# Output tail of a two-block network: the last square summed by TensorE, the output products shared with GpSimd, the stores reordered

## The diff under test

Three things are changed, all in the last stage. TensorE takes the last square of tile 1 (job 15) straight from ScalarE's result: it sums the accumulated squares of the other seven chunks, then adds the four columns of the last square into the same bank, and VectorE's `add(15)` is gone. Some output products are GpSimd's: chunks 5, 6 and 7 of tile 0, and 6 and 7 of tile 1. VectorE does its five of tile 0 ahead of `residual(15)`. The stores go in a fixed new order.

```diff
+        OUT_POOL = ((5, 6, 7), (6, 7))
+        OUT_DVE = [[c for c in range(KC) if c not in pooled] for pooled in OUT_POOL]
+        OUT_ORDER = ((0, 1, 5, 2, 3, 6, 4, 7), (0, 1, 2, 6, 3, 4, 7, 5))
+
+        def oout_scale(eng, ti, chunks, signal):
+            eng.wait_ge(xo_scaled, XO0 + 14 + 2 * ti)
             for c in chunks:
-                dve.tensor_tensor(norm6.x(c, ti), norm6.x(c, ti), norm6.rs[:, ti, :], ALU.mult).then_inc(norm_sems["ready"], 1)
+                eng.tensor_tensor(norm6.x(c, ti), norm6.x(c, ti), norm6.rs[:, ti, :], ALU.mult).then_inc(norm_sems[signal], 1)
+
+        def oout_pool(pool):
+            for ti in range(2):
+                norm6.wait(pool, "rstd_ready", ti + 1)
+                oout_scale(pool, ti, OUT_POOL[ti], "ready_pool")
...
-                for c in range(KC):
-                    norm6.wait_ready(sp, ti * KC + c + 1)
+                for c in OUT_ORDER[ti]:
+                    what, chunks = ("ready_pool", OUT_POOL) if c in OUT_POOL[ti] else ("ready", OUT_DVE)
+                    norm6.wait(sp, what, (len(chunks[0]) if ti else 0) + list(chunks[ti]).index(c) + 1)
                     sp.dma_start(t["out"][:, c, TN * ti:TN * ti + TN], xo[:, c, TN * ti:TN * ti + TN]).then_inc(stored, 16)
...
             add(14)
-            oout_scale(dve, 0, range(0, KC - 2))
+            norm6.wait(dve, "rstd_ready", 1)
+            oout_scale(dve, 0, OUT_DVE[0], "ready")
             residual(15)
-            oout_scale(dve, 0, range(KC - 2, KC))
-            add(15)
             norm6.dve_root(dve, 1)
-            oout_scale(dve, 1)
+            norm6.wait(dve, "rstd_ready", 2)
+            oout_scale(dve, 1, OUT_DVE[1], "ready")
...
-            norm6.pe_cols(pe, 1, 16)
+            col = bank(norm6.sum_banks[1])
+            pe.wait_ge(squares_added, oout_squares.added0 + oout_squares.FREE + 15)
+            for b in range(TN // P):
+                pe.matmul(col[:, b:b + 1], oout_squares.acc[:, 1, b * P:b * P + P], inv_d[:, 0:1], start=b == 0, stop=False,
+                          skip_group_check=True)
+            pe.wait_ge(squares_done, oout_squares.squared0 + 16)
+            for b in range(TN // P):
+                m = pe.matmul(col[:, b:b + 1], oout_squares.sq[:, 1, b * P:b * P + P], inv_d[:, 0:1], start=False, stop=b == TN // P - 1,
+                              skip_group_check=True)
+            m.then_inc(norm_sems["sq_used"], 1)
             norm6.pe_spread(pe, 1)
...
                 win_pool(pool)
+                oout_pool(pool)
```

More of the change, by code:

```diff
@@ L3356, in oout_split @@
             return {0: 2, 3: 3, 5: 4, 7: 5, 9: 6, 11: 7}.get(j)
-        def oout_scale(dve, ti, chunks=range(KC)):
-            norm6.wait(dve, "rstd_ready", ti + 1)
-            dve.wait_ge(xo_scaled, XO0 + 14 + 2 * ti)
-            for c in chunks:
-                dve.tensor_tensor(norm6.x(c, ti), norm6.x(c, ti), norm6.rs[:, ti, :], ALU.mult).then_inc(norm_sems["ready"], 1)
+        OUT_POOL = ((5, 6, 7), (6, 7))
[3 more added lines that the diff above has]
+            eng.wait_ge(xo_scaled, XO0 + 14 + 2 * ti)
+            for c in chunks:
+                eng.tensor_tensor(norm6.x(c, ti), norm6.x(c, ti), norm6.rs[:, ti, :], ALU.mult).then_inc(norm_sems[signal], 1)
[3 more added lines that the diff above has]
+                oout_scale(pool, ti, OUT_POOL[ti], "ready_pool")
         def oout_sp(sp):
```

## The program it belongs to

```python
def _rmsnorm(x, g):
    xf = x.astype(jnp.float32)
    y = xf * lax.rsqrt(jnp.mean(xf * xf, axis=-1, keepdims=True) + EPS)
    return (y * g.astype(jnp.float32)).astype(x.dtype)
...
            x_new = x + gt * _odd_out(cb, cc, cx, cg, att, ag, o_c_conv_w[i], o_w_out[i])
            ...
            x = x_new
    return _rmsnorm(x, final_norm)
```

## Where the time went without the edit

| what | value |
|---|---|
| median of 3 runs | 2017.92 us (2017.2 to 2019.26) |
| profiled execution, its time | 2016.39 us |
| profiled execution, its span | 2014.6 us |
| PE busy | 1951.1 us, 97% |
| DVE busy | 1464.9 us, 73% |
| POOL (GpSimd) busy | 332.7 us, 17% |
| chain that ended last, by engine | PE 84%, DVE 8%, ACT 4% |
| PEclk from 1995.0 to 2003.0 us | 1.00 |
| PEclk from 2003.0 to 2003.8 us | 0.88 |
| PEclk from 2003.8 us to the end | 0.50 |

### One profiled run, no edit

The page is one execution under the profiler, slowest core; times in us unless marked ns, Lnnn a source line. Parts: engine busy times, 40 slices in busy tenths (PEclk is TensorE's granted clock), DMA queues, the critical chain, the costliest instruction groups (busy, mean ns, idle before and its releaser), DMA issues.

```text
span 2014.6 us, 26668 instructions
## 1 busy us (share of the span) xinstructions
PE 1951.1 (97%) x9854; PEld 1608.3 (80%) x9854; DVE 1464.9 (73%) x2538; ACT 895.1 (44%) x1717; POOL 332.7 (17%) x282
## 2 busy tenths in 40 slices
PE   6999999999999999999999999999999999999997
PEld 4877787888887788877788888788877777888785
DVE  7378876778888988878889997674374366777744
ACT  5266553655556543332631243652252245555522
POOL 2034432333332000000300011100020012222200
PEclk9999999999999999999999999999999999999998
DMA  3276861455655555454241166233132210101312
GB/s 124 103 209 189 225 173 42 162 179 188 208 182 180 169 168 157 142 170 136 58 132 41 43 150 160 92 110 146 43 113 69 85 49 27 40 27 43 115 48 94
DMA packets 78945, 241.37 MB, mean 120 GB/s; under 512 B 9312, under 2 KB 22240, under 8 KB 74848
## 3 DMA queue, kind: packets, MB, share of 16 engines
q1 hardware_dynamic: 72096, 192.12, 29.2%
q0 software_dynamic: 4272, 38.75, 8.0%
q10 hardware_dynamic: 2448, 8.79, 1.1%
HBM read 195.63 MB, written 68.16 MB: 131 GB/s over the span
## 4 chain that ended last, share of the span: by engine, by line
PE 84%; DVE 8%; ACT 4%; issue 2%; DMA 1%; POOL 1%; SPq 0%; DVEq 0%; ACTq 0%; POOLq 0%
PE banks L178 25%; PE banks L180 25%; PE banks L179 25%; PE banks L918 3%; PE banks L901 3%; PE banks L934 1%; ACT logits L1111 1%; PE banks L936 1%; DVE wL L173 1%; PE banks L357 1%; DVE mod_junk L2104 1%; DVE logits L987 1%; DVE norm_v L339 1%; DVE x_squares_acc L240 1%; DVE xo L3362 0%
## 5 line engine op out<-in xcount | busy, mean ns | idle before, releaser
L178 PE MATMUL banks<-u2H,wH 128*128 128x512 f32 (+1 forms) x704 | 259.9, 369 | 6.6 <-POOL u2L L440 3.1
L179 PE MATMUL banks<-u2L,wH 128*128 128x512 f32 (+1 forms) x704 | 255.8, 363 | 0.0
L180 PE MATMUL banks<-u2H,wL 128*128 128x512 f32 (+1 forms) x704 | 255.6, 363 | 0.0
L173 DVE TENSOR_TENSOR wL<-raw,wH 128x1024 fp32r<-128x1024 f32 x101 | 125.6, 1244 | 63.6 <-ACT wH L168 63.4
L1142 POOL TENSOR_SCALAR logits<-logits,stat 128x256 f32<-128x256 f32 (+3 forms) x96 | 120.6, 1278 | 264.9 <-DVE stat L1017 264.8
L2508 DVE SCALAR_TENSOR_TENSOR conv_out<-conv_in,par,conv_out 128x1295 f32<-128x1295 f32 x108 | 162.7, 1565 | 0.6
L178 PEld LDWEIGHTS banks<-u2H,wH 128*128 128x128 f32 x704 | 132.9, 189 | 29.9 <-issue 6.5
L180 PEld LDWEIGHTS banks<-u2H,wL 128*128 128x128 f32 x704 | 132.8, 189 | 21.2
L179 PEld LDWEIGHTS banks<-u2L,wH 128*128 128x128 f32 x704 | 133.0, 189 | 19.9 <-issue 0.2
L168 ACT CAST wH<-raw 128x1024 fp32r<-128x1024 f32 x101 | 105.7, 1048 | 73.9 <-DMA raw<-in_wstream 71.9
L178 PE MATMUL banks<-kpH,formH 128*128 128x512 f32 x336 | 131.9, 392 | 4.8 <-DVE hm L2124 2.4
(11 more groups left out here) (428 smaller groups left out, 5130.6 us busy)
## 6 DMA issues: line engine op xcount, KB each, us to landing
raw<-in_wstream SPq DMA_DIRECT2D x101, 512.0 KB, 3.6
mod_w<-in_mod_w SPq DMA_DIRECT2D x48, 512.0 KB, 4.1
hidden_scratch<-hid SPq DMA_DIRECT2D x64, 256.0 KB, 3.7
sraw<-in_sstream SPq DMA_DIRECT2D x28, 512.0 KB, 5.9
sums_scratch<-in_sblocks POOLq DMA_DIRECT2D x12, 1024.0 KB, 11.6
kpR<-hidden_scratch SPq DMA_DIRECT2D x24, 512.0 KB, 5.3
formR<-sums_scratch SPq DMA_DIRECT2D x28, 256.0 KB, 2.7
side_sum<-side_tap POOLq DMA_DIRECT2D x11, 647.5 KB, 5.7
```

Source lines behind the costliest of these rows:

```text
L173: eng.tensor_tensor(wL[:, u % R, :], raw[:, u % R, :], wH[:, u % R, :].bitcast(F32), ALU.subtract)\
L178: first = pe.matmul(out, aH, bH, start=start, stop=False, skip_group_check=more)
L179: pe.matmul(out, aH, bL, start=False, stop=False, skip_group_check=more)
L180: return first, pe.matmul(out, aL, bH, start=False, stop=stop, skip_group_check=more)
```

## On the chip

New time over old: 1.0016, so close to no change.

Over 20 runs of each, the changed kernel took 2021.73 us (median) and the kernel before 2018.4 us: a ratio of 1.0016, 95% interval [1.0009, 1.0023]. The medians differ by 3.3 us: the changed kernel is slower, inside the forecast range and 1.1 us above the forecast 2020.6 us. The profiled execution of the changed kernel took 2022.36 us, with a span of 2020.5 us.

The account below looks back on a forecast made before the run. The prediction took a serial chain from last residual to stores as the bound. It summed +2.4 (late residual) - 1.65 (dropped add) + 2.1 (tile 1) = +2.9 us, forecasting 2020.6 us, range 2015.8 to 2022.4 us.

Parts of the forecast that it names:

- The bound: End of the kernel: a serial chain of last residual, square, sums, root, spread, copy, products and stores sets the end.
- The last residual: Tile 0: VectorE's add and five products interleave with three of GpSimd's, so the last residual starts about 2.4 us late.
- The turns: Output products: an operation with two SBUF inputs on VectorE or GpSimd waits until the other engine's has ended.
- The dropped add: Last square's sum: TensorE finishes about when ScalarE's last gain ends, so the root starts at 2000.78, not 2002.44: 1.65 us saved.
- The clock: Spread of the factor: the new factor comes 0.8 us late, which keeps the spread at the low clock.
- the side remark: Spread of the factor: starting before the granted clock falls to 0.5 is perhaps worth another 1.0 us.
- the forecast's strongest way to the other side: Tail: engines do not take turns; residual on time, root 1.65 us earlier, spread at full clock; kernel takes 2015.2 us.
- Tile 1: Last products and stores: VectorE's third product ready 4.2 us after the factor, was 1.9; six stores remain; 2.1 us lost.

## Looking back

### Why the prediction was right

**The main cause.** The changed kernel is 0.16% slower, about 3 us, because VectorE and GpSimd can't run these products side by side. Each multiplies one SBUF tile by another, and while one engine's operation runs the other's waits. That cost 2.18 us ahead of the last residual (VectorE's last gated add, `residual(15)`) and, with the fixed order of the stores, 1.92 us in tile 1; against these 4.10 us stands 1.15 us saved by the dropped add. With the products shared, four of VectorE's eleven took 1.75 to 1.78 us and four of GpSimd's five 1.71 to 1.76. When VectorE read the factor from PSUM, with GpSimd doing the same five products from SBUF, all of VectorE's took 0.67 to 0.69 us, four of GpSimd's five 1.27 to 1.29, both losses were gone, and the kernel was at 0.9994 [0.9985, 1.0002] of the one before where the change was at 1.0016 [1.0009, 1.0023]. The Trainium skill, page SBUF — State Buffer, section Who interferes with whom, says that a VectorE instruction with two SBUF inputs contends with a GpSimd instruction that reads SBUF, and that what they contend for is an exclusive lock. The traces agree: 1.78 us against 0.68, and the products of the two engines ended in turn.

**The bound.** That a serial chain sets the end was right. From the second-last residual to the end, 22.17 us became 25.12 in the profiled executions, +2.95 us against a forecast of +2.9; the medians of the runs differ by 3.3. (Added to the 2017.92 us from which it set out, the forecast's own sum gives 2020.8 and not 2020.6 us.)

**The last residual, forecast 2.4 us late.** It came 2.18 us late. It was to be late because VectorE's add and five products would alternate with three of GpSimd's. The turns were forecast from an earlier pair of subtractions, where GpSimd took 1.21 us for 256 columns against 1.29 for 512 alone; in the tail the same pattern showed, a GpSimd product every 1.7 us with one VectorE product between. With GpSimd's three products of tile 0 alone, the stretch from the residual before to the last one was still 8.50 us instead of 6.31; with them given back, it was 6.31.

**The dropped add, forecast to save 1.65 us.** It saved 1.15. The step that failed is the claim that TensorE would be done with its columns when ScalarE ends its last gain. I took that end as the bound, but TensorE needed 1.05 us for the last square's four columns, as long as it needed for the sums before, and started them only at the end of the square. ScalarE's root came 1.77 us after the square's start; it was 2.91 before, and the forecast had 1.25. With this part alone the kernel took 0.9990 [0.9982, 0.9999] of the time before: it is the one part that pays, and by the traces the others gave it back more than three times over (4.10 us against 1.15).

**The clock, forecast to keep the spread slow.** It did: 2.07 us, at a granted clock of 0.50. What was wrong is the side remark that an earlier spread would catch the full clock and win 1.0 us. In three kernels the last residual was on time and the spread began 4.0 us after it. With the last square's part alone, and with VectorE reading the factor from PSUM, it still ran at 0.50, in 2.07 us; with only two products of tile 1 shared, a program that is the same up to there, it ran at the full clock in 1.12 us. So this gain comes in some executions and not in others. It is also why the forecast's strongest way to the other side, no turns and 2015.2 us, was too low on its own terms: with the turns gone the kernel took 2015.84 us where the one before took 2017.35 in the same series, 1.5 us less and not 2.7.

**Tile 1, forecast to lose 2.1 us.** It lost 1.92. The stores were already the limit: 2.10 MB kept the DMA engines busy for 5.6 of 7.99 us in one block, so faster products could bring nothing; with VectorE reading from PSUM they were through in 3.67 instead of 4.91 us, and the stretch was again 7.99. Slower ones opened two holes. The forecast put VectorE's third product 4.2 us after the factor, with six stores still to run; it came at 4.03. With only two products of tile 1 shared this stretch stayed at 9.89 us although nothing before it was late. The larger part of the loss needed the stores' order as well as the late products: finished chunks of GpSimd waited behind VectorE chunks that the turns had delayed. With the order set to that in which products really ended, the stretch took 8.65 us, 1.26 less. The forecast had the size and the path, but did not say that another order would avoid most of it.

**Two errors that cancelled.** The saving was put 0.5 us too high, and the losses 0.4 us too high (2.4 + 2.1 = 4.5 against 2.18 + 1.92 = 4.10). That the sum came within 0.1 us of the traces is luck of that kind; the terms themselves were right to a half microsecond each.

**What stays open.** By run times the kernels with one tile's sharing can't be told from each other or from the one before (1.0007 [0.9999, 1.0016] with tile 0, 1.0005 [0.9996, 1.0013] with tile 1), and the better order of stores, at 1.0008 [0.9999, 1.0017], can't be told from the change itself; these parts are told apart only by the stretches of one trace each. Where the last 0.66 us of tile 1's loss go was not tested; the products still ended as late as 5.8 us after the first began. By how much the varying fall of the clock adds to the mean was not measured.

### What to carry to other kernels

Before work is moved from VectorE to GpSimd, look at where the operands lie: with two SBUF inputs on both engines they took turns here, and the eight shared products took 5.83 us where VectorE alone needed 4.91; with one operand of VectorE's read from PSUM, both ran at full rate (0.68 and 1.29 us a product). Look also at what limits the end: where stores fill the DMA engines in one block, faster producers bring nothing. A fixed order of stores must follow the order in which chunks end when the engines interfere, not the one in which they would end alone.

### What the runs showed of the hardware that was not expected

The granted clock does not fall at a fixed time after TensorE's last dense work. The rows give the stretch around the fall in two kernels that are the same program up to the spread: the one with the last square's part alone, where the last residual started at 2000.53 us, and the one that also shares two products of tile 1, where it started at 2000.03 (columns: stretch, its length, busy time and instructions of PE, PEld, DVE, ACT and POOL, clock, DMA share, GB/s):

```profile
2003.50:2004.00 0.50, 0.00 (x0) 0.00 (x0) 0.46 (x4) 0.00 (x0) 0.00 (x0) 1.00 1.02 385
2004.00:2004.50 0.50, 0.00 (x0) 0.00 (x0) 0.47 (x3) 0.00 (x0) 0.00 (x0) 0.83 0.26 94
2004.50:2005.00 0.50, 0.47 (x1) 0.48 (x2) 0.00 (x0) 0.00 (x0) 0.00 (x0) 0.50 0.00 0
```

```profile
2004.50:2005.00 0.50, 0.50 (x2) 0.00 (x0) 0.00 (x0) 0.00 (x0) 0.00 (x0) 1.00 0.00 0
2005.00:2005.50 0.50, 0.15 (x1) 0.00 (x0) 0.00 (x0) 0.31 (x1) 0.00 (x0) 0.72 0.00 0
2005.50:2006.00 0.50, 0.00 (x0) 0.00 (x0) 0.20 (x1) 0.27 (x1) 0.00 (x0) 0.50 0.00 0
```

In the first the clock fell from 2.4 to 1.2 GHz between 3.5 and 4.0 us after the last residual's start, in the second between 5.0 and 5.5, with the same work on TensorE up to 2.5 us after it. The spread of the factor costs 1.12 us on one side of this and 2.07 on the other, and the last square's sums 1.05, 1.49 or 1.79.

The second finding is how the two engines wait. Neither starved the other: in both tiles, while both had such work, they alternated one instruction each. In tile 1 the ends came at 2012.39 (GpSimd), 2012.95 (VectorE), 2014.07 (GpSimd) and 2014.62 us (VectorE), so that VectorE's 512 columns added 0.56 us and GpSimd's 1.12. The wait shows as a longer instruction and not as idle time before it.
